# GpSimd gathers the next head's first four U rows between V rows 7 and 8 of a head

**Profiler page.** How to read it: one execution, slowest core, us unless ns; L and a number is a source line. 1 busy time by engine, 2 the same in 40 slices (tenths; PEclk the granted TensorE clock), 3 DMA queues, 4 the chain that set the end, 5 groups by cost and what they waited for, 6 DMA issues and landing times.

```text
span 3630.0 us, 29986 instructions
## 1 busy us (share of the span) xinstructions
PE 2573.9 (71%) x9143; PEld 1493.4 (41%) x9147; DVE 1946.1 (54%) x2824; ACT 625.1 (17%) x1167; POOL 2117.5 (58%) x1262
## 2 busy tenths in 40 slices
PE   8999667667666666667992996666767666666665
PEld 8988423333232222223791785322323222222222
DVE  6143555556555555555399416555555555555554
ACT  4434200000010000111340443100000010000000
POOL 7876655556555555655581568555555555555554
PEclk9999888888888888888996898888888888888887
DMA  7654899999999999999861357999999999999997
GB/s 229 185 165 149 334 378 396 393 390 408 378 383 377 384 381 391 402 388 392 285 182 46 106 161 268 401 388 385 403 384 405 386 380 380 375 378 374 373 383 314
DMA packets 249459, 1203.29 MB, mean 331 GB/s; under 512 B 24389, under 2 KB 108725, under 8 KB 117686
## 3 DMA queue, kind: packets, MB, share of 16 engines
q0 software_dynamic: 147456, 1073.81, 74.6%
q1 hardware_dynamic: 101942, 128.66, 11.4%
HBM read 1200.29 MB, written 2.10 MB: 331 GB/s over the span
## 4 chain that ended last, share of the span: by engine, by line
PE 40%; DMA 26%; DVE 12%; issue 11%; POOL 9%; ACT 1%; DVEq 1%; POOLq 0%; ACTq 0%; SPq 0%
PE ps L655 27%; DMA proj<-in_peer_u,expert_u 25%; POOL proj L401 8%; DVE proj L1160 7%; PE ps L454 4%; PE ps L455 4%; PE ps L456 4%; DVE proj L1039 1%; POOL w_low L380 1%; PE ps L448 1%; DVE proj L998 1%; DVE proj L995 0%; ACT scratch L862 0%; PE ps L604 0%; PE ps L569 0%
## 5 line engine op out<-in xcount | busy, mean ns | idle before, releaser
L655 PE MATMUL ps<-vring,scratch 128*128 128x512 f32 x4032 | 1809.9, 612 | 913.3 <-ACT scratch L862 913.3
L1160 DVE CUSTOM_DVE_ANT_0 proj<-proj,xn 128x2048 f32<-128x2048 f32 x512 | 1187.5, 2320 | 1003.9 <-DMA proj<-in_peer_u,expert_u 996.8
L655 PEld LDWEIGHTS ps<-vring,scratch 128*128 128x128 f32 x4032 | 791.0, 197 | 1932.2 <-issue 1570.0
L401 POOL DMA_INDIRECT proj<-in_peer_u,expert_u x512 | 926.5, 1810 | 523.2 <-DVE dots L1160 389.7
L410 POOL DMA_INDIRECT vring<-in_peer_v,expert_v x512 | 628.0, 1227 | 695.9 <-PE ps L655 615.6
L380 POOL TENSOR_TENSOR w_low<-raw,w_high 128x1024 fp32r<-128x1024 f32 x224 | 558.7, 2498 | 269.1 <-ACT w_high L706 267.9
L857 ACT ACTIVATE gelu<-dots 128x16 f32<-128x16 f32 x32 | 6.9, 216 | 2070.7 <-DVE dots L1160 2070.7
L454 PE MATMUL ps<-zT_high,w_high 128*128 128x256 f32 x1152 | 335.4, 291 | 18.3 <-POOL w_low L380 18.2
L456 PE MATMUL ps<-zT_high,w_low 128*128 128x256 f32 x1152 | 331.4, 288 | 0.0
L455 PE MATMUL ps<-zT_low,w_high 128*128 128x256 f32 x1152 | 331.3, 288 | 0.0
L706 ACT ACTIVATE w_high<-raw 128x1024 fp32r<-128x1024 f32 x224 | 238.0, 1065 | 374.3 <-PE ps L456 374.3
(11 more groups left out here) (158 smaller groups left out, 1207.2 us busy)
## 6 DMA issues: line engine op xcount, KB each, us to landing
raw<-in_ev_w_in SPq DMA_DIRECT2D x64, 512.0 KB, 3.7
raw<-in_od_w_in SPq DMA_DIRECT2D x64, 512.0 KB, 3.8
raw<-in_ev_w_out SPq DMA_DIRECT2D x32, 512.0 KB, 4.1
raw<-in_peer_w_q SPq DMA_DIRECT2D x32, 512.0 KB, 4.4
raw<-in_od_w_out SPq DMA_DIRECT2D x32, 512.0 KB, 4.1
proj<-in_peer_u,expert_u POOLq DMA_INDIRECT x512, 8.8
vring<-in_peer_v,expert_v POOLq DMA_INDIRECT x512, 10.1
h<-in_x SPq DMA_DIRECT2D x2, 1024.0 KB, 6.0
```

The source lines that it names most:

```text
L401: g.indirect_dma_start(out=uslot[j % USLOTS], out_offset=None, in_=peer_u.rearrange("l e d -> (l e) d"), in_offset=bass.IndirectOffsetOnAx ...
L655: last = mm(ps[:, 4 * b + q, :], diag[:, j, :], vslot[j % VSLOTS][:, q * BANK:(q + 1) * BANK], start=False, stop=False)
L1160: v.tensor_tensor_reduce(out=slot, in0=slot, in1=xn[:, b, :], scale=1.0, scalar=0.0, op0=ALU.mult, op1=ALU.add, accum_out=dots[:, j:j + 1] ...
```

**Timings so far.**

| What | Value |
|---|---|
| Median of three runs | 3617.61 us |
| Span of the profiled execution | 3630.0 us |
| TensorE busy | 2573.9 us (71%) |
| VectorE busy | 1946.1 us (54%) |
| GpSimd busy | 2117.5 us (58%) |
| Gathers by GpSimd's queue | 1073.81 MB, 74.6% of the DMA engines' span |
| DMA rate, mean of the span | 331 GB/s |
| GELU of 13 heads of layer 0, first to last | 679.25 to 1712.46 us |

**Reference program.**

```python
scores = jnp.einsum('thpk,hpnk->thpn', q, subkeys)
s_top, i_top = lax.top_k(scores, PEER_TOPK)
cand_s = s_top[:, :, 0, :, None] + s_top[:, :, 1, None, :]
cand_i = i_top[:, :, 0, :, None] * PEER_NKEYS + i_top[:, :, 1, None, :]
f_s, f_pos = lax.top_k(cand_s.reshape(t, PEER_HEADS, kk), PEER_TOPK)
e_idx = jnp.take_along_axis(cand_i.reshape(t, PEER_HEADS, kk), f_pos, axis=-1)
gates = jax.nn.softmax(f_s, axis=-1)
uc = jnp.take(u_tab, ic, axis=0)          # ic: e_idx of a block of 128 tokens, all heads
act = gc * jax.nn.gelu(jnp.einsum('cd,ced->ce', xc, uc), approximate=False)
vc = jnp.take(v_tab, ic, axis=0)
out = jnp.einsum('ce,ced->cd', act, vc)
```

**Modification.** After V 0 to 7 of a head GpSimd now issues U 0 to 3 of the next head, and then V 8 to 15 of this one; U 4 to 15 of the next head follow. No wait is altered: U 0 still waits for the next head's `expert_u`. The two loops over the blocks' heads become one loop over 14 heads with the first and the last head outside; 15 heads of a layer have the new order, the last has no head behind it.

```diff
-                for j in range(TOPK):
-                    gather_v(L, 0, 0, j)
-                for b in range(BLOCKS):
-                    with pool.Fori(1 - b, HEADS) as i:
-                        for j in range(TOPK):
-                            gather_u(L, b, i, j)
-                        for j in range(TOPK):
-                            gather_v(L, b, i, j)
+                def head(i, first_u, more):
+
+                    for j in range(first_u, TOPK):
+                        gather_u(L, 0, i, j)
+                    for j in range(VSLOTS):
+                        gather_v(L, 0, i, j)
+                    if more:
+                        for j in range(USLOTS):
+                            gather_u(L, 0, i + 1, j)
+                    for j in range(VSLOTS, TOPK):
+                        gather_v(L, 0, i, j)
+
+                head(0, TOPK, True)
+                with pool.Fori(1, BLOCKS * HEADS - 1) as i:
+                    head(i, USLOTS, True)
+                head(BLOCKS * HEADS - 1, USLOTS, False)
```

**Outcome.** Slower: a run takes 0.56% more time than it did.

The change took 3631.02 us (median of 20 runs, 3616.14 to 3642.92), the kernel before, run beside it, 3614.78 us (20 runs, 3591.58 to 3636.08). The ratio is 1.0056 with a 95% interval of 1.0035 to 1.0076: slower by 16 us by the medians and by 20 by the ratio, half a microsecond or a little more for each of the 30 heads that have the new order. All ratios here leave out runs over 1.5% above the fastest of their kernel, the slow ones: two of the kernel before (3647.84 and 3654.73 us) and one with a longer choice (3671.38 us).

What follows compares the result with a forecast made beforehand. The gathers were taken to bound the expert stage. Removing the paced V stretch and a U ring turn, but adding a wait, made each head 2 us later, or nearer 1: 30 to 60 us over 30 heads, so 3650 us, range 3560 to 3725.

Steps and rivals of the forecast that it cites:

- The queue runs dry when U 0 is issued: Expert stage: eight V rows behind the last U row land by about 1127.5, the next head's numbers are written at 1127.3.
- U 4 comes 2 us later per head, or nearer 1: Next head's U 4 there at 1165 against 1163.06 before; nearer 1 us if part of 7.41 us was queueing behind V 15.
- The 7.41 us from U 0's issue to its dot product: Time U 0 took from issue to dot product before the change, used to land U 0 at about 1135.
- 29.9: Gathers after U 0: eleven rows and U 4 follow at full rate, 12 x 2.49 = 29.9 us.
- From U 4 on both orders are alike: Rest of a head after U 4: no difference between the orders, so the 2 us delay, or nearer 1, stays.
- The forecast of 30 to 60 us: Whole kernel: the later U 4, 2 us per head or nearer 1, makes 30 to 60 us over 30 heads.
- the larger chance: Whole kernel: slower by over 1% was given 0.45, within 1% 0.33.
- The strongest way to the other side: DMA queue: V rows still queued when U 0 comes, nothing runs dry, 3476 us; faster by over 1% had chance 0.22.
- The size, 4.7 us per head: Saving if nothing runs dry: a turn of the U ring, 2.7 us, and the TensorE-paced V stretch, about 2 us.
- The full rate: Gathers: 421 GB/s from the trace, 2.49 us per 1.05 MB row, 80 us per head against 86.1 measured.

**Why the prediction was nearly right, and where it was not.**

U 0 to 15 and V 0 to 15 are the gathers of a head in their order; times after the weights are means over heads of one profiled execution. The main cause of the outcome: GpSimd issues in order, and the change puts a wait ahead of U 0 of the next head, hence of V 8 to 15 too, until VectorE has written the next head's expert numbers, 17.1 us after the weights. By then the DMA queue has emptied. The order without that wait (U 0 to 3 gathered by older numbers, so with wrong experts but the same bytes) took 3510.10 us, with it 3631.02: the wait costs 121 us, 4.0 per head. Against before, 3615.44 us beside it, the order without the wait gains 105. The two nearly cancel, and 16 us of loss are left.

- **The queue runs dry when U 0 is issued.** The prediction had the eight V rows queued behind the head's last U row land, at 2.49 us each, just as the numbers are written. Right: 16 to 20 us after the weights the change moves 128 GB/s in the mean of its heads, and 356 in the next 4 us, where the same order without the wait moves 425 and 423. That is (297 + 67) x 4 / 424 = 3.4 us lost per head, just what U 4 is late by against that run (54.2 against 50.9 us after the weights). The head is 4.2 us longer than there (87.0 against 82.8); where the last 0.9 us, behind U 4, come from is not shown.
- **U 4 comes 2 us later per head, or nearer 1.** Right: 54.2 us after the weights against 52.5, 1.7 later. But the terms missed both ways. The 7.41 us from U 0's issue to its dot product, read from the order of before, was too large: with an empty queue one head shows 5.67 us, which points to time behind V 15 in the rest. The 0.8 us from the writing of the numbers to U 0's issue were not counted, and the twelve rows after U 0 took 30.8 us (23.5 to 54.2), not 29.9. That these errors nearly cancel was luck. The Trainium skill, DMA: Bandwidth & Descriptors, section "Anatomy of one DMA — SWDGE (gpsimd) path", puts a transfer issued by GpSimd at 2.0 us plus its bytes at 436 GB/s, for this row of 1.05 MB an estimate of 4.4 us; the trace, from the start of the issue to the use, has 5.67, and the trace decides.
- **From U 4 on both orders are alike.** This step failed. From U 4's dot product to the next weights the change needs 32.8 us, before 34.3. U 4 to 7 now stand in the queue one behind the other, three rows take 7.5 us instead of 8.0, and U 8 follows U 4 after 10.5 us instead of 11.7. So 1.5 of the 1.7 us is given back in these two executions. The size is loose, for the order of before varies: in the profiled execution with that order in the new loop, U 4 came at 51.9 us and needed 34.0 to the next weights, so that against it the change loses 2.3 and gets 1.1 back. The forecast of 30 to 60 us came out as 16: within 1% rather than over it, where the larger chance was put.
- **The strongest way to the other side, 3476 us if the queue never runs dry.** The condition did not hold, but the mechanism is real: with U 0 to 3 of the next head put behind V 11, which was issued 17.8 us after the weights, about when the numbers are written, nothing ran dry and the kernel took 3508.97 us, 2.65% under before. The size, 4.7 us per head, was 3.5 (106 / 30).
- **The parts that could have been to blame and were not, or hardly.** The single loop with the order of before took 0.9993 of before's time (0.9948 to 1.0038). A choice of experts 5.5 us longer cost 172 us in the new order (one run) and nothing in the old (ratio 1.0000, 0.9965 to 1.0034), so it is the place of the wait that costs, not VectorE's work. TensorE's later V rows hold little up: VectorE waits for them ahead of writing `expert_v`, between the dot products of U 7 and U 8, for 0.40 to 0.83 us in 9 of the 32 heads, 5.75 us in all, which it never did before. That is about a third of the 16 us lost at most, and it goes with the wait: in the order without it VectorE does not wait there.

The full rate itself was 418 to 428 GB/s in stretches with a full queue of the heads shown. The Trainium skill, HBM Reference, section "Specifications (TRN2)", has a core that streams alone at about 425 GB/s, and these traces agree.

**What to carry to other kernels.**

In a queue that issues in order, a wait is charged to everything behind it: before a transfer is moved forward, compare when its inputs are ready with when the transfers already queued will have landed. Here four more V rows ahead of the wait turned a loss of 0.56% into a gain of 2.65%, with U 0 itself arriving 7 us later. What counted was whether the DMA queue held work all the time, and the GB/s of 4 us stretches showed that at once, while the page's slices of 91 us, nearly all at nine tenths in the expert stages before and after, did not.

**What the runs showed of the hardware that was not expected.**

- GpSimd's issue of one gather took 0.94 us, but 2.0 to 3.04 us in 429 of the 459 that began while VectorE's dot product ran. The timeline of the kernel after:

```profile
1186.91 2.29 DVE L1168 CUSTOM_DVE_ANT_0 proj<-proj,xn 128x2048 f32<-128x2048 f32 x1 [0.36 <-DMA proj<-in_peer_u,expert_u]
1189.62 2.29 DVE L1168 CUSTOM_DVE_ANT_0 proj<-proj,xn 128x2048 f32<-128x2048 f32 x1 [0.40 <-DMA proj<-in_peer_u,expert_u]
1189.67 3.04 POOL L401 DMA_INDIRECT proj<-in_peer_u,expert_u  x1 [2.32 <-DVE dots L1168]
...
1193.02 2.16 POOL L401 DMA_INDIRECT proj<-in_peer_u,expert_u  x1 [0.30 <-issue]
1195.49 0.93 POOL L410 DMA_INDIRECT vring<-in_peer_v,expert_v  x1 [0.30 <-issue]
```

- In 8 or 9 of the 30 heads one U issue comes 2 us late: it starts 5.4 us or more after the start of the dot product that frees its slot, where others mostly take 3.1 to 3.4. Before it fell mostly on U 10, in the change on U 14 or 15. Counted in the order of issue, from the tenth head on it comes every 96 gathers before, which is every third head; in the change it comes 96 gathers after the last one too, once 192. In the change the 8 heads that have it last 89.1 us, the other 22 86.3; before it is 87.4 (9 heads) and 86.7 (21). What it is stays open. If its new place caused that difference, it would make about 15 us, as much as the whole loss; but with the order of before in the new loop the two kinds of head differ by 1.4 us and with the longer choice in the old order by 2.6, so that this is not shown.
- With a full queue the time hardly varied: 3507.54 to 3511.01 us over four runs with U 0 to 3 behind V 11, against 3579.18 to 3630.77 over eleven runs of the kernel before beside them. The traces show the same within one execution: from the first weights of a layer to the last it was 1241.6 and 1242.4 us in the two layers with U 0 to 3 behind V 11, 1303.8 and 1307.9 in the change, and 1262.3 and 1314.1 with the order of before in the new loop. Why is open.
